# Moving the sample's past-token taps of four channel blocks from TensorE matmuls to VectorE multiply-adds

## The diff under test

Two new inputs are loaded on the sync queue: `tapc`, the 30 taps of past tokens of each channel, and `pastc`, the past tokens of channels 0 to 511 in float32 (128 partitions, 4 blocks, 30 times 16 sequences), after the second `enb` is written. After the padded queries of the first half, VectorE makes 120 instructions (30 taps times 4 blocks) of up to 128x64 float32 that build the past part of the sample's convolution in `accs`, in the order tap by tap over the four blocks, so that an instruction waits for the one four before it. TensorE's matmuls with `past` and their loads stay for blocks 4 to 7 alone; blocks 0 to 3 keep the one with the new tokens. Before the squares of blocks 0 to 3, VectorE adds `accs` to the sample's columns of `cv`.

```diff
@@ -212,7 +213,10 @@
 
     HT = [hA, hB]
     CV = [over(rT0, 38528, "cv0", [128, 8, 1152], BF16, 56960), nc.alloc_sbuf_tensor_at("cv1", [128, 8, 1024], BF16, offset=rHA)]
-    halo = over(rT0, 65152, "halo", [128, 8, 8, 4], BF16, END)
+    tapc = over(rT0, 66464, "tapc", [128, 4, 30], F32, END)
+    pastc = over(rT0, 0, "pastc", [128, 4, 480], F32, 7680)
+    accs = over(rVM, 16384, "accs", [128, 4, 64], F32, 17408)
+    halo = over(rT0, 65152, "halo", [128, 8, 8, 4], BF16, 66456)
 
     qpad = over(rT0, 56960, "qpad", [128, 4, 512], BF16, 61056)
     S0b = [over(rT0, 2048 * i, f"S0b{i}", [128, 1024], BF16, 16384) for i in range(8)]
...
@@ -415,7 +420,8 @@
             if hf:
                 pe.wait_ge(*o_hb.ge(c))
             else:
-                pe.wait_ge(*e_sb[k].ge(c))
+                if c >= 4:
+                    pe.wait_ge(*e_sb[k].ge(c))
                 ps_s = ps.take(pe, "conv", hf, c, 2)
             for h in H:
                 p = ps.take(pe, "conv", hf, c, h)
...
@@ -425,8 +431,8 @@
                     for b in range(5):
                         w = wc[h][:, i * 5 + b, :]
                         ins = pe.matmul(p[:, i * 128:(i + 1) * 128], lhsT=w, rhs=rep[k][:, g, 4 - b:132 - b], start=(b == 0), stop=(b == 4))
-                        if hf == 0:
-                            ins = pe.matmul(ps_s[:, g * 16:(g + 1) * 16], lhsT=w, rhs=past[k][:, g, 4 - b, :] if b else rep[k][:, g, 132:148], start=(b == 0), stop=(b == 4))
+                        if hf == 0 and (b == 0 or c >= 4):
+                            ins = pe.matmul(ps_s[:, g * 16:(g + 1) * 16], lhsT=w, rhs=past[k][:, g, 4 - b, :] if b else rep[k][:, g, 132:148], start=(b == 0), stop=(b == (4 if c >= 4 else 0)))
                 ins.then_inc(*g_conv.up(hf, c, h))
                 ps.give(("conv", hf, c, h), a_co, hf, c, h)
             if hf == 0:
...
@@ -1113,6 +1119,20 @@
                 for c in S_ZA:
                     s_out(S_ZA[c])
 
+            if hf == 0:
+                dve.wait_ge(*e_tapc.ge())
+                dve.wait_ge(*e_pastc.ge())
+                for k in range(30):
+                    n = min(64, 480 - 16 * k)
+                    for c in range(4):
+                        src, w = pastc[:, c, 16 * k:16 * k + n], tapc[:, c, k:k + 1]
+                        if k == 0:
+                            ins = TSC(out=accs[:, c, :], in0=src, scalar1=w, scalar2=None, op0=ALU.mult)
+                        else:
+                            dve.wait_ge(*v_acc.ge(k - 1, c))
+                            ins = STT(out=accs[:, c, 0:n], in0=src, scalar=w, in1=accs[:, c, 0:n], op0=ALU.mult, op1=ALU.add)
+                        ins.then_inc(*v_acc.up(k, c))
+
             def og(j):
                 dve.wait_ge(*g_on.ge(hf, j))
                 if j == 0:
...
@@ -1200,6 +1220,11 @@
             nt = HALF + 64 * (hf == 0)
             for c in range(8):
                 dve.wait_ge(*e_cv[c % 4].ge(hf, c))
+                if hf == 0 and c < 4:
+                    dve.wait_ge(*v_acc.ge(29, c))
+                    t = tokens_s(cv[:, c, :])
+                    TT(out=t, in0=t, in1=accs[:, c, :].rearrange("p (o s) -> p o s", o=4), op=ALU.add).then_inc(*v_add.up(c))
+                    dve.wait_ge(*v_add.ge(c))
                 for to, of in zip(parts_t(hf, sq[:, c, :]), parts(hf, cv[:, c, :])):
                     ins = TT(out=to, in0=of, in1=of, op=ALU.mult)
                 ins.then_inc(*v_sq.up(hf, c))
...
@@ -1396,7 +1421,9 @@
                 pool.dma_start(out=tap[c % 2][:].rearrange("p a b c -> p (a b c)"), in_=tap_d[c]).then_inc(*e_tap[c % 2].up(hf, c))
 
             def load_sb(c):
-                if c >= 2:
+                if c < 4:
+                    return
+                if c >= 6:
                     pool.wait_ge(*g_conv.ge(0, c - 2, 1))
                 pool.dma_start(out=past[c % 2][:].rearrange("p g m s -> p (g m s)"), in_=sbuf_d[c]).then_inc(*e_sb[c % 2].up(c))
 
...
@@ -1552,6 +1579,9 @@
         for j in range(6, 9):
             load_xr(0, j)
         sp.dma_start(out=vec[:, 2048:2144], in_=vec_d).then_inc(*e_vec.up("rest"))
+        sp.dma_start(out=tapc[:].rearrange("p c k -> p (c k)"), in_=tapc_d).then_inc(*e_tapc.up())
+        sp.wait_ge(*a_enb.ge(0, 1))
+        sp.dma_start(out=pastc[:], in_=sconv[0:512, :].rearrange("(c p) t -> p c t", p=128)).then_inc(*e_pastc.up())
         for hf in H:
             nb = len(BL[hf])
             if hf:
```

More of the change, by code:

```diff
@@ L89, in build_program @@
     cst_d = dti("cst", [128, 32])
+    tapc_d = dti("tapc", [128, 120])
     vec_d = dti("vec", [128, 96])
@@ L251, in build_program @@
     g_row = sig("mm_row")
-    e_pT, e_css, e_csu, e_gsp = [dsig("d_" + n) for n in ("pT", "css", "csu", "gsp")]
+    e_pT, e_css, e_csu, e_gsp, e_tapc, e_pastc = [dsig("d_" + n) for n in ("pT", "css", "csu", "gsp", "tapc", "pastc")]
+    v_acc, v_add = sig("v_acc"), sig("v_add")
     g_h, g_r, g_V, g_z, g_K, g_Q, g_kdT, g_za = [sig("mm_" + n) for n in ("h", "r", "V", "z", "K", "Q", "kdT", "za")]
@@ L1698 @@
     tap = np.ascontiguousarray(tap.transpose(3, 6, 0, 5, 1, 4, 2).reshape(8, 128, 320))
+    tapc = np.ascontiguousarray(f(w_dw)[0][0:30, 0:512].reshape(30, 4, 128).transpose(2, 1, 0).reshape(128, 120))
     if _NC is None:
@@ L1716 @@
             "sconv": np.ascontiguousarray(state_conv[0, sl].transpose(2, 1, 0).reshape(D, 480)),
-            "sbuf": np.ascontiguousarray(past), "tap": tap,
+            "sbuf": np.ascontiguousarray(past), "tap": tap, "tapc": tapc,
             "wslab": wslab, "wpe": wpe, "con": con, "wup": wup, "cst": cst, "vec": vec, "row": np.ascontiguousarray(row),
```

## What the kernel has to compute

```python
def causal_dwconv(u, buf, w, b):
    '''u: (B, T, C); buf: (B, W-1, C) previous inputs; w: (W, C); b: (C,).'''
    ext = jnp.concatenate([buf.astype(u.dtype), u], axis=1)
    out = lax.conv_general_dilated(ext, w[:, None, :].astype(u.dtype), window_strides=(1,), padding='VALID',
                                   dimension_numbers=('NWC', 'WIO', 'NWC'), feature_group_count=u.shape[-1])
    return out + b, ext[:, -(CONV_WIDTH - 1):]
...
    q, k, v, z_a, r, glu_in, z_b, g_a, g_b = jnp.split(h @ w_in, SPLIT_POINTS, axis=-1)
    u = glu_a * jax.nn.sigmoid(glu_g)
    cv, new_buf = causal_dwconv(u, conv_buf, w_dw, b_dw)
    cv = jax.nn.silu(layernorm(cv, g_ln, b_ln))
    y_b = (cv * jax.nn.silu(z_b)) @ w_b_out
```

## Where the time went without the edit

| what | value |
|---|---|
| time, median of 3 runs | 861.51 us (860.9 to 861.81) |
| the profiled execution's own time; its span | 861.76 us; 860.7 us |
| spans of the cores | 858.3 to 860.7 us |
| TensorE busy | 831.9 us (97%) |
| VectorE busy | 504.4 us (59%) |
| ScalarE busy; GpSimd busy | 404.2 us (47%); 215.6 us (25%) |
| chain that ended last, share of TensorE | 91% |
| granted TensorE clock, mean by core | 0.996 to 0.998 of full |

### Profiler output for the unedited kernel

The page is one execution under the profiler, slowest core; times in us unless marked ns, Lnnn a source line. Parts: engine busy times, 40 slices in busy tenths (PEclk is TensorE's granted clock), DMA queues, the critical chain, the costliest instruction groups (busy, mean ns, idle before and its releaser), DMA issues.

```text
span 860.7 us, 17040 instructions; the slowest of 8 cores (858.3 to 860.7 us)
## 1 busy us (share of the span) xinstructions
PE 831.9 (97%) x5832; PEld 472.9 (55%) x5832; DVE 504.4 (59%) x836; ACT 404.2 (47%) x824; POOL 215.6 (25%) x369
## 2 busy tenths in 40 slices
PE   4899999999999999999999999999999999999995
PEld 1446667777765666665444444456665444444542
DVE  3768304766648543664588592276784764336577
ACT  2485444556758404432356644346675840120244
POOL 2610105555320202110176001156542000000032
PEclk9999999999999999999999999999999999999998
DMA  8875723566575798958434869676667339949113
GB/s 208 174 120 98 116 53 56 99 117 111 102 105 103 137 204 156 216 149 207 70 123 141 172 159 216 159 145 104 130 116 167 77 54 190 242 151 154 43 50 147
DMA packets 52727, 114.92 MB, mean 134 GB/s; under 512 B 26066, under 2 KB 30290, under 8 KB 46755
## 3 DMA queue, kind: packets, MB, share of 16 engines
q0 software_dynamic: 18448, 63.49, 45.8%
q1 hardware_dynamic: 34196, 50.35, 18.6%
HBM read 145.96 MB, written 19.65 MB: 192 GB/s over the span
## 4 chain that ended last, share of the span: by engine, by line
PE 91%; DVE 3%; issue 2%; DMA 2%; ACT 1%; POOL 1%; SPq 0%; DVEq 0%; ACTq 0%; POOLq 0%
PE ps L324 51%; PE ps L347 18%; PE ps L335 7%; PE ps L427 5%; PE pst L374 2%; DMA xa<-x_p 2%; PE ps L723 1%; PE ps L626 1%; PE ps L576 1%; PE ps L596 1%; PE ps L595 1%; PE ps L450 1%; PE ps L356 0%; PE ps L398 0%; PE pst L408 0%
## 5 line engine op out<-in xcount | busy, mean ns | idle before, releaser
L324 PE MATMUL ps<-hA,slab 128*128 128x384 bf16 (+1 forms) x1344 | 211.5, 317 | 2.1 <-ACT zr L924 1.4
L324 PE MATMUL ps<-hB,slab 128*128 128x512 bf16 x896 | 198.4, 379 | 0.0
L324 PEld LDWEIGHTS ps<-hA,slab 128*128 128x128 bf16 x1344 | 129.9, 98 | 76.6 <-issue 3.8
L324 PEld LDWEIGHTS ps<-hB,slab 128*128 128x128 bf16 x896 | 86.5, 98 | 102.0 <-issue 2.5
L1343 POOL DMA_DIRECT2D slab<-wslab x52 | 31.0, 600 | 285.6 <-PE ps L324 167.7
L1419 POOL DMA_DIRECT2D rep<-ur x128 | 67.2, 561 | 91.9 <-DVE ur L1153 43.9
L1151 DVE TENSOR_TENSOR ur<-sg,ps 128x384 bf16<-128x384 bf16 (+2 forms) x40 | 23.2, 581 | 83.7 <-PE ps L324 83.7
L347 PE MATMUL ps<-slab,x1T 128*128 128x512 bf16 x256 | 58.5, 379 | 0.0
L324 PE MATMUL ps<-za,slab 128*128 128x384 bf16 (+2 forms) x320 | 58.3, 342 | 0.0
L937 ACT ACTIVATE gT<-ps 128x384 bf16<-128x384 f32 (+2 forms) x40 | 20.7, 521 | 79.2 <-PE ps L324 79.1
L347 PE MATMUL ps<-slab,mT 128*128 128x512 bf16 x256 | 57.5, 379 | 0.2 <-DVE mT L1277 0.2
(11 more groups left out here) (189 smaller groups left out, 1315.9 us busy)
## 6 DMA issues: line engine op xcount, KB each, us to landing
slab<-wslab POOLq DMA_DIRECT2D x46, 1024.0 KB, 13.9
xt<-x_p SPq DMA_DIRECT2D x16, 512.0 KB, 13.8
S0f<-sgla SPq DMA_DIRECT2D x16, 512.0 KB, 13.0
gss<-S0f SPq DMA_DIRECT2D x16, 512.0 KB, 7.7
y_p<-xt SPq DMA_DIRECT2D x15, 512.0 KB, 2.6
xa<-x_p SPq DMA_DIRECT2D x8, 512.0 KB, 15.7
S0b<-sgla POOLq DMA_DIRECT2D x16, 256.0 KB, 7.8
xb<-x_p SPq DMA_DIRECT2D x8, 512.0 KB, 14.8
```

The costliest lines, as they stand in the source:

```text
L324: ins = pe.matmul(p[:, 0:n], lhsT=sl[:, k * 512 + off:k * 512 + off + 128], rhs=src[:, k, c0:c0 + n], start=(k == 0), stop=(k == 7))
```

## Expected

TensorE was taken as the bound, busy 88.2 of 88.9 us in the first half's attention and convolution steps. 861.5 - 3.2 = 858.3 us, additions free, put at 858.4 us; range 857.0 to 860.8 us.

## Measured

The kernel needs nearly the same time, 0.28% less.

The changed kernel takes 859.25 us (median of 11 runs, 858.19 to 859.87), the kernel before 861.33 us in the same measurement. The two medians are 2.1 us apart. The ratio of the two kernels is 0.9972, 95% interval 0.9963 to 0.9980: 2.4 us faster, between 1.7 and 3.2 us. Executions in which the cores of one die were granted a lower clock, such as one of the 11 of the kernel before (1020.4 us), count in no ratio and no mean here. The profiled execution took 859.25 us, with spans of the cores from 855.9 to 858.2 us (858.3 to 860.7 us before).

A forecast was written before the change was run, and what follows sets the result against it.

The forecast's parts named there:

- The price of a narrow matmul: TensorE, convolution blocks 0 to 3: a narrow matmul costs 25 ns, so 128 removed save 3.2 us, all on the path.
- VectorE's chain fits into its idle time: VectorE in z_a: 120 added instructions take 15.7 us or 23 us; either fits in 33.7 us of idle time.
- The way to the other side: VectorE's chain over 0.3 us apiece, 36 us or more; first block waits for PSUM banks, near 863 us; slower 0.06.
- The additions before the squares: VectorE, before the squares: four additions cost about 1 us within 10.81 us idle behind them; TensorE does not wait.
- The term left out: Loads: four of past tokens go, one of like size comes, off the path; no time counted for them.

## Review

### Why the prediction was right, and what it left out

The forecast was 858.4 us, from 3.2 us less on TensorE and nothing given back. Measured were 859.25 us and a gain of 2.4 us (1.7 to 3.2 us).

**The main cause.** The kernel is faster because TensorE is spared 128 narrow matmuls of 16 columns in four convolution blocks of the first half, at a place where it was busy for 88.2 of 88.9 us. With TensorE's part of the change alone, and nothing of VectorE's or the loads, the stretch of the eight attention and convolution steps fell from 97.78 to 94.54 us (mean of eight cores), and the kernel took 858.18 us against 861.63 us (ratio 0.9958, 0.9936 to 0.9980). The span averaged over cores and executions fell by the same 3.25 us (856.15 against 859.40 us).

**The price of a narrow matmul, right.** It was read from the distance of starts: a block of 40 wide and 40 narrow matmuls took 3.26 us, one of 40 wide ones 2.25 us, so 25 ns each. A block after the change takes 2.46 us, and 2.25 us + 8 x 25 ns makes 2.45 us. Their durations (170 ns each in the records) overlap in the pipeline and would have given 22 us for 128. The 25 ns are nearly a floor: with 64 columns instead of 16 a narrow matmul cost 30 ns, although the 48 columns more are 20 ns at 2.4 GHz. The Trainium skill ("TensorE: Matmul & The Clock Gate", section "Back-to-back issue gap") puts matmuls of 1 to 64 columns at an issue floor of about 25 ns. At 16 columns the trace agrees (25 ns); at 64 columns the measured 30 ns is somewhat over it.

**VectorE's chain fits into its idle time, right.** The prediction held 15.7 us (0.13 us for an instruction) and 23 us (0.19 us) both possible in 33.7 idle us; the trace has 0.193 us and 23.0 us (94.85 to 117.9 us). No row of the kernel before showed 0.19 us, so that it came out so closely is partly luck, but the forecast did not hang on it. The first GLU product was due at 128.86 us. With the multiply-adds, the additions and the loads added and no matmul taken out, the stretches up to the end of the convolution steps were as before (59.80 us against 59.94, 77.74 against 77.71, 97.76 against 97.78). The trace records no idle time of VectorE between them, so no wait for the instruction four before shows. Whether the scalar from memory or the semaphores make it 0.193 us and not the 0.13 us of a product of two tensors, no run told.

**The way to the other side, not taken, but real.** It was that the chain of multiply-adds overruns the first GLU product and TensorE runs out of PSUM banks. With the multiply-adds made twice over, 46 us of work, that is what happened: TensorE stood for 5.67 us, and the spans of the four cores that kept their clock (0.993) were 8.4 us longer than those of the same cores of the changed kernel. In the changed kernel the chain is done 10.9 us before the first product is due. That the semaphores would make an instruction cost over 0.3 us did not show: it took 0.193 us with them.

**The additions before the squares, right.** They cost VectorE 1.3 us of its idle time at the statistics (9.48 us left of 10.81), and TensorE does not wait for them: its stretch from the sample's scores to w_b_out is 55.72 us before and after.

**The term left out.** The prediction said that four loads of past tokens go and one of like size comes, off the path, and looked only at when its data are needed. That step failed, in size and in effect. Two loads come, and they move twice as much: the sync queue has 1.04 MB more, GpSimd's queue 0.53 MB less. And they are not free. Every kernel that has the two new loads on the sync queue takes longer from its last w_b_out matmul to the end, as means of eight cores:

| kernel | new loads | VectorE's 120 | last stretch, us |
|---|---|---|---|
| before | no | no | 131.90 |
| TensorE's part alone | no | no | 131.89 |
| changed, loads taken out | no | yes | 131.84 |
| changed, VectorE's work taken out | yes | no | 132.41 |
| VectorE's part alone | yes | yes | 132.45 |
| changed | yes | yes | 132.50 |

That is 0.6 us given back. Two more kernels agree: 131.79 us without the loads (narrow matmuls of 64 columns), 132.53 us with them (multiply-adds made twice). So do averages over all executions: with TensorE's part and the loads 856.58 us, with TensorE's part and VectorE's work but no loads 855.97 us. The time is behind the last two stores of y, on the queue of the loads: on core 5 they landed after 2.0 to 2.4 us before and after 2.5 to 3.2 us in the changed kernel.

The traces show what these stores meet. Near the end the DMA engines also fetch 8 KB of instructions (one packet of queue 14, of the kind that the profile calls instruction). In the four kernels without the loads, 32 cores in all, this fetch starts 1.45 to 2.31 us after the first data packet of the two stores, and their last data packet ends after 1.50 to 1.74 us, before the fetch or hardly touched by it. In the four kernels with the loads, again 32 cores, the fetch starts after 0.81 to 1.10 us, in the middle of the stores' packets (after 1.45 and 1.51 us on two cores), and the last of these ends after 2.00 to 3.02 us. It ends 0.64 to 0.85 us after the end of the fetch on every one of these cores, whether the fetch took 0.31 or 1.27 us. So a few packets of the stores end only after the fetch. That the fetch holds them up is an inference: the start of the fetch alone does not decide it (at 1.45 and 1.49 us nothing was late without the loads, at 1.45 and 1.51 us with them it was), and no run moved the fetch alone. Why it comes earlier with two loads of which the larger is issued at 66.6 us was not found either: the two were only taken out together, and no run changed their size or their queue.

**What is left.** Of 3.25 us, 0.6 us were given back at the end, which leaves 2.65 us. The measured 2.4 us (1.7 to 3.2 us) agree with that, and so do the spans averaged over cores and executions (856.67 against 859.40 us, 2.7 us). The profiled executions differ further by 0.4 us in the start (60.34 against 59.94 us), but that mean lay between 59.48 and 60.05 us in the other experiments, with the loads and without them, so it is variation between executions. The stretch from w_b_out to the second half, 165.7 us on most cores, was 0.1 to 0.6 us longer on three cores of the changed kernel's execution (two of them waited 0.3 and 0.4 us for the merged branches `mT`); it was 0.5 us longer on one core with TensorE's part alone too, so no part of the change was shown to cause it.

### What to carry to other kernels

A small matmul costs its issue distance, not its columns and not its recorded duration: read it as the difference of two blocks that the same trace holds, with and without it. Moving such work to an engine with an idle stretch pays in full as long as the chain ends before that engine's next product is due; look up that time, and compute the chain from the pitch of like instructions. Loads that are "off the path" by their data can still cost time elsewhere: look at the last transfers of the program before and after, and at the instruction fetches among them.

### What the runs showed of the hardware

- The last data packet of the two last stores of y ended 2.00 to 3.02 us after their first one in the kernels with the two loads, and after 1.50 to 1.74 us without them (32 cores each), and the kernel ended 0.6 us later. With the loads an instruction fetch of 8 KB began 0.81 to 1.10 us after that first packet on 30 of the 32 cores, and the last data packet ended 0.64 to 0.85 us after the fetch on all 32; without them the fetch began 1.45 us after it or later. That the fetch is the cause was not isolated.
- TensorE, idle for 5.66 us behind VectorE's doubled chain, came back with a granted clock of 0.50 (1.2 GHz of 2.4): 16 matmuls of up to 384 columns took 4.65 us. At full clock 24 of them take 3.7 us, so 16 take about 2.5 us; by this estimate the half clock cost 2.2 us, and with the 5.7 us of standing that makes 7.9 of the 8.1 us by which this stretch was longer. The Trainium skill ("TensorE: Matmul & The Clock Gate", section "What's actually happening") names 1.2 GHz as the clock of an idle array; the trace agrees.
- A chained float32 multiply-add of 128x64 with a scalar from memory has a pitch of 0.193 us on VectorE; a product of two tensors of the same size (one of them in PSUM, bf16 result) has 0.13 us. What makes the difference was not isolated.
